# A transformer block and an RWKV block on one core: the first modulation taken tile by tile of its output, with seven input products walking along behind it

## The chip, the cores and the metric

The kernel runs on one core of a Trainium2 chip. The metric is the device time of one execution in microseconds (us); the figures are medians of several runs. The engines work side by side and meet only at semaphores: TensorE (PE), VectorE (DVE), ScalarE (ACT), GpSimd (POOL) and the queue of SyncE (SP), which issues nearly all loads.

## The reference, cut to what matters

Two blocks are computed one after the other on x of 512 tokens by 1024 channels. What the change touches is the opening of the first block and two later places:

```python
mod = c @ w_ada + b_ada                       # 1024 -> 6 * 1024, one row
sh_a, sc_a, gt_a, sh_m, sc_m, gt_m = split(mod, 6)
h = rmsnorm(x, g_mix) * (1 + sc_a) + sh_a
z = h @ w_in                                  # q, keys, values, gates, latents, merge gates
...                                           # two attentions, merge, x = x + gt_a * (y @ w_out)
h = rmsnorm(x, g_mlp) * (1 + sc_m) + sh_m
x = x + gt_m * (square(relu(h @ w_fc1)) @ w_fc2)
x = rmsnorm(x, g_final)                       # then the second block, which ends in a rmsnorm too
```

## The kernel before

Everything is kept transposed: a tile is 128 channels by 512 tokens, and h has eight of them (KT = 8). A product in float32 precision is made of three fast ones: each operand is split into a rounded high part and the rest. `three` (L757) issues the three matmuls for one 128-row tile of h (high by high, low by high, high by low weight: L763, L764, L765), so one product over eight tiles is 24 matmuls.

**The loads.** All weights come in blocks of 128 x 1024 floats (512 KB), in the order written in `weight_blocks()` (the list BLOCKS), through a ring of four buffers `raw` (NRAW = 4). SP issues them one by one in that order (L661). Ahead of each issue it waits until the block four places back has been used, and a block whose buffer isn't free holds up all blocks behind it. A block of kind "split" is used when POOL has made its low part. A "raw" block of the modulation, ("ada", s, k), is used when DVE has taken it.

**The splitting.** For each "split" block ACT copies `raw` to `whi` (L1296) and POOL then computes `wlo = raw - whi` (L680). There are two places in whi and wlo (NHL = 2), so ACT waits until TensorE is done with the product two places back.

**The modulation.** c times w_ada is done on DVE: `ada_take(s, k)` (L1751 for k = 0, L1754 after) multiplies the k-th block of section s by a column of c and adds it to a sum of 128 x 1024. When all eight are in, `ada(s)` on TensorE (L786) adds the 128 partitions by eight one-column matmuls, and `ada_done(s)` (L1759) adds the bias. Sections 0 and 1 (shift and scale of the first norm) come first of all loads, sixteen blocks. Only when both are complete are the eight tiles of h made: DVE multiplies (L1736), ACT rounds to the high part (L1331), DVE subtracts for the low part (`low`, L1717). Sections 2 and 3 are loaded one block beside each input product, 4 and 5 beside the sixteen merge gates.

**The front.** The list FRONT writes out the order of the sixteen input products z (128 output channels each; three of them, INSIDE, come inside the first attention), of the eight pieces ("ck", kv, q) that run over the compressed keys and values (L939), and of the small steps between. TensorE then starts the first attention ("CS", L855).

**The first MLP.** Its products are fc1 and fc2, in four chunks of eight; in the order of the weights chunk 0 of fc1 comes first, then chunk 1 of fc1. For each tile m of fc1 ACT does, in this order, the relu into sq (L1335), the high part of the weights of tile m + 2 (`weights_ahead(SPLIT_AT[what] + 2)`), and the high part of the hidden tile m (`high`, L1331). DVE squares (L1943) and makes the low part (L1717). Nothing but split blocks is loaded there.

**The end.** DVE scales the eight tiles of x (L1977), and SP stores all of them by one DMA once the last is ready (L667).

## Time and profile before

| | |
|---|---|
| median of 3 runs | 2230.45 us (2228.89 to 2232.15) |
| the profiled execution | 2229.57 us, its span 2227.8 us |
| mean granted clock of TensorE | 0.973 |
| TensorE busy | 2094.4 us, 94% |
| first product of h starts | 44.77 us |
| first attention starts | 172.16 us |
| HBM read | 178.27 MB |

A time in a row is its start in us from the start of the span, and behind it the duration. A line with "xN" merges N instructions. In brackets stands how long the engine had been idle before, and what ended that. The profiled execution is 0.9 us shorter than the median.

### The profile page before, as it was taken

How to read it: one execution, taken by the hardware profiler on the slowest of the kernel's cores; microseconds unless marked ns; L12 is line 12 of the kernel's file. 1: busy time of each engine (PE TensorE's matmuls, PEld its weight loads, DVE VectorE, ACT ScalarE, POOL GpSimd, SP SyncE). 2: the span in 40 equal slices, each digit the busy share in tenths (PEclk: the TensorE clock that was granted, in tenths of full speed). 3: DMA queues.
4: the chain of work that ended last, by engine and by line, in shares of the span. 5: the costliest groups of instructions: out<-in, count | busy, mean ns of one | idle time of the engine just before them, and what ended most of it. 6: DMA issues, size and time to landing. Idle time of an engine off the chain costs nothing. (4 is left out here: it accounts for less than half of the span.)

```text
span 2227.8 us, 35971 instructions
## 1 busy us (share of the span) xinstructions
PE 2094.4 (94%) x14896; PEld 1642.6 (74%) x14896; DVE 1154.6 (52%) x1803; ACT 785.7 (35%) x1292; POOL 731.4 (33%) x347
## 2 busy tenths in 40 slices
PE   6898889999899999989999999999999998999997
PEld 5785566887688888767767777776777786888885
DVE  6426775332652342736678767767713456523322
ACT  2335656223332232442333333333334333322321
POOL 0321020444344444443232233223233443444442
PEclk9989999999999999989999999999999999999998
DMA  7541011533233333331111111111132432333331
GB/s 263 180 140 39 30 48 48 182 121 95 69 101 95 95 95 95 93 106 42 33 44 46 35 33 48 43 35 40 45 110 75 133 95 76 91 95 98 95 95 57
DMA packets 51456, 186.88 MB, mean 84 GB/s; under 512 B 5728, under 2 KB 6880, under 8 KB 50784
## 3 DMA queue, kind: packets, MB, share of 16 engines
q1 hardware_dynamic: 47520, 174.49, 25.1%
q10 hardware_dynamic: 3776, 10.09, 1.3%
q8 instruction: 120, 1.97, 0.4%
q14 instruction: 40, 0.33, 0.0%
HBM read 178.27 MB, written 6.29 MB: 83 GB/s over the span
## 5 line engine op out<-in xcount | busy, mean ns | idle before, releaser
L680 POOL TENSOR_TENSOR wlo<-raw,whi 128x1024 fp32r<-128x1024 f32 x266 | 644.0, 2422 | 1323.7 <-ACT whi L1296 1323.6
L763 PE MATMUL psum<-ah,whi 128*128 128x512 f32 x1288 | 539.0, 419 | 28.1 <-POOL wlo L680 16.6
L764 PE MATMUL psum<-ah,whi 128*128 128x512 f32 x1288 | 512.8, 398 | 0.0
L765 PE MATMUL psum<-ah,wlo 128*128 128x512 f32 x1288 | 511.6, 397 | 0.0
L1296 ACT ACTIVATE whi<-raw 128x1024 fp32r<-128x1024 f32 x266 | 280.1, 1053 | 367.6 <-PE psum L765 304.6
L763 PEld LDWEIGHTS psum<-ah,whi 128*128 128x128 f32 x1288 | 247.3, 192 | 102.5 <-POOL wlo L680 27.0
L765 PEld LDWEIGHTS psum<-ah,wlo 128*128 128x128 f32 x1288 | 247.7, 192 | 55.1
L764 PEld LDWEIGHTS psum<-ah,whi 128*128 128x128 f32 x1288 | 248.1, 193 | 43.6 <-issue 0.2
L2006 DVE SCALAR_TENSOR_TENSOR x<-upad,vec,x 128x512 f32<-128x512 f32 x240 | 210.7, 878 | 5.1
L763 PE MATMUL psum<-hidden,whi 128*128 128x512 f32 x536 | 213.1, 398 | 0.0
L765 PE MATMUL psum<-hidden,wlo 128*128 128x512 f32 x536 | 212.7, 397 | 0.0
L764 PE MATMUL psum<-hidden,whi 128*128 128x512 f32 x536 | 212.6, 397 | 0.0
L1717 DVE SCALAR_TENSOR_TENSOR hidden<-tmp,hidden 128x512 fp32r<-128x512 f32 x72 | 154.1, 2140 | 48.9 <-ACT hidden L1331 48.9
L765 PEld LDWEIGHTS psum<-hidden,wlo 128*128 128x128 f32 x536 | 101.2, 189 | 24.7
L764 PEld LDWEIGHTS psum<-hidden,whi 128*128 128x128 f32 x536 | 101.3, 189 | 24.5
L763 PEld LDWEIGHTS psum<-hidden,whi 128*128 128x128 f32 x536 | 101.3, 189 | 24.4
L1335 ACT ACTIVATE sq<-psum 128x512 f32<-128x512 f32 (+2 forms) x88 | 49.3, 574 | 195.2 <-PE psum L765 194.6
L1943 DVE TENSOR_TENSOR tmp<-sq 128x512 f32<-128x512 f32 x64 | 48.7, 761 | 104.9 <-ACT sq L1335 102.2
L1951 DVE TENSOR_TENSOR x<-psum,x 128x512 f32<-128x512 f32 x32 | 22.1, 692 | 142.2 <-PE psum L765 142.2
L1953 DVE SCALAR_TENSOR_TENSOR x<-psum,mod,x 128x512 f32<-128x512 f32 x32 | 24.0, 750 | 116.4 <-PE psum L765 116.3
L1428 ACT ACTIVATE sm<-sm,stat 128x128 f32<-128x128 f32 (+3 forms) x96 | 53.2, 555 | 41.8 <-DVE stat L1858 41.4
L1171 PEld LDWEIGHTS psum<-iy,ip 64*64 64x64 f32 x1280 | 40.8, 134 | 30.1 <-issue 30.1
(340 smaller groups left out, 2851.2 us busy)
## 6 DMA issues: line engine op xcount, KB each, us to landing
raw<-in_w SPq DMA_DIRECT2D x322, 512.0 KB, 3.6
x<-in_x SPq DMA_DIRECT2D x1, 2048.0 KB, 8.2
x_kept<-x ACTq DMA_DIRECT2D x1, 2048.0 KB, 9.4
ao_kept<-ao ACTq DMA_DIRECT2D x8, 256.0 KB, 2.2
aof<-ao_kept ACTq DMA_DIRECT2D x1, 2048.0 KB, 12.2
x<-x_kept ACTq DMA_DIRECT2D x1, 2048.0 KB, 9.1
out<-x SPq DMA_DIRECT2D x1, 2048.0 KB, 6.3
lwt<-in_lw ACTq DMA_DIRECT2D x8, 128.0 KB, 2.1
```

The costliest lines, as they stand in the source:

```text
L680: pool.tensor_tensor(wlo[:, s % NHL, :], raw_of(SPLITS[s]), whi[:, s % NHL, :].bitcast(F32), ALU.subtract).then_inc(lo_done, 1)
L763: pe.matmul(dst, wh, h_, start=first, stop=False)
L764: pe.matmul(dst, wh, l_, start=False, stop=False)
L765: return pe.matmul(dst, wl, h_, start=False, stop=last)
L1171: mm = pe.matmul(b[own, t * CH:t * CH + CH], ip[hh][own, t, :], iy[hh][own, t, :], start=True, stop=True)
L1296: act.activation(whi[:, s % NHL, :], raw_of(SPLITS[s]), ACT.Copy).then_inc(hi_done, 1)
L1335: emptied_by(act.activation(dst, bank(name) if src is None else src, kw.pop("func", ACT.Copy), **kw), name)
L1428: act.activation(probs[:, u % PROBS[tag], 0:w], probs[:, u % PROBS[tag], 0:w], ACT.Exp, bias=st[:, u % PROBS[tag], 0:1], scale=-1.0, accum ...
L1717: dve.scalar_tensor_tensor(dst_lo, tmp[:, n % NTMP, :], bias, dst_hi.bitcast(F32), ALU.add, ALU.subtract).then_inc(hl_ready, 1)
L1943: dve.tensor_tensor(slot(("hid", n, c, m)), sq[:, e % 2, :], sq[:, e % 2, :], ALU.mult).then_inc(pre_split, 1)
L1953: emptied_by(dve.scalar_tensor_tensor(x[:, m, :], bank(what), gate(m), x[:, m, :], ALU.mult, ALU.add), what)
L2006: ins = dve.scalar_tensor_tensor(acc, src, tap, acc, ALU.mult, ALU.add)
```

## The change

The sixteen blocks of sections 0 and 1 are cut another way: block ("mod", m, half) holds, for output tile m, four of the eight k tiles of both shift and scale. `take_mod` works on 128 x 256, and each tile m of h is made as soon as its own shift and scale are known. For the first three tiles (BY_PE) the second half isn't taken by DVE: TensorE multiplies those weights by the columns of c itself (`sum_mod`). Seven input products (AHEAD) have places for their weights (`hi_weight` and `lo_weight`, `place`: whi's two and five more in the room of later buffers) and go along h, tile by tile (`ahead`); their blocks are loaded between those of mod. POOL multiplies x by the spread-out root (into spread_x), ACT applies shift and scale. Section 2 is loaded beside the products of FRONT, 3 and 4 beside the gates, and 5 beside chunk 0 of fc1. x is loaded by four DMAs, the constants' vector by two, and the output is stored by eight. FRONT has a new order.

```diff
-FRONT = [("z", 4), ("z", 5), ("z", 11), ("bkv", 0), ("z", 12), ("bkv", 1), ("ck", 0, 0), ("z", 13), ("ck", 0, 1), ("z", 14), ("ck", 0, 2),
-         ("z", 15), ("ck", 0, 3), ("z", 10), ("ck", 1, 0), ("z", 7), ("ss", "cq"), ("ck", 1, 1), ("z", 9), ("root", "cq"), ("ck", 1, 2),
-         ("z", 6), ("norm", "cq"), ("ck", 1, 3), ("z", 8), ("kc",), ("gt",), ("vt", 0), ("vt", 1), ("ss", "ckv"), ("ada", 2), ("vc",), ("z", 0),
-         ("root", "ckv"), ("norm", "ckv")]
+AHEAD = [("z", 11), ("z", 4), ("z", 12), ("z", 5), ("z", 13), ("z", 14), ("z", 15)]
+FRONT = [("z", 10), ("bkv", 0), ("z", 7), ("bkv", 1), ("ck", 0, 0), ("ss", "cq"), ("ck", 0, 1), ("z", 9), ("root", "cq"), ("ck", 0, 2), ("ck", 0, 3),
+         ("z", 6), ("norm", "cq"), ("ck", 1, 0), ("ck", 1, 1), ("z", 8), ("ss", "ckv"), ("ck", 1, 2), ("kc",), ("root", "ckv"), ("ck", 1, 3),
+         ("gt",), ("norm", "ckv"), ("vt", 0), ("vt", 1), ("z", 0), ("vc",)]
 INSIDE = [("z", 1), ("z", 2), ("z", 3)]
 Q_PARTS = {2 * TT * i + q: (f, 2 * q, 2 * q + 2) for i, f in enumerate(INSIDE) for q in range(4)}
 CK_PARTS = LP // 4
-Z_ORDER = [f for f in FRONT if f[0] == "z"] + INSIDE
+Z_LATE = [f for f in FRONT if f[0] == "z"] + INSIDE
 def ada_beside(f):
-    n = Z_ORDER.index(f)
-    return "ada", 2 + n // KT, n % KT
+    n = Z_LATE.index(f)
+    return [("ada", 2, n)] if n < KT else []
+BY_PE = 3
...
+def mod_count(m):
+    return KT * m - KT // 2 * min(m, BY_PE)
+def begun(m):
+    return min(m + 2, len(AHEAD))
...
 def weight_blocks():
-    out = [("raw", ("ada", s, k)) for s in range(2) for k in range(KT)]
+    out = []
+    for m in range(KT):
+        out += [("raw", ("mod", m, half)) for half in range(2)]
+        out += [("split", f) for f in AHEAD[begun(m - 1) if m else 0:begun(m)]]
     for f in FRONT + INSIDE:
         if f[0] == "z":
-            out += [("split", f), ("raw", ada_beside(f))]
+            out += [("split", f)] + [("raw", what) for what in ada_beside(f)]
         elif f[0] == "ck":
             out.append(("raw", f))
     out += [("split", ("uq", i)) for i in range(MH // 2)] + [("split", ("uk",)), ("split", ("uv",))]
     for m in range(16):
-        out += [("split", ("gate", m)), ("raw", ("ada", 4 + m // KT, m % KT))]
+        out += [("split", ("gate", m)), ("raw", ("ada", 3 + m // KT, m % KT))]
...
-    return [("split", (f"fc{half}", n, c, m)) for half, c in mlp_order() for m in range(KT)]
+    out = []
+    for half, c in mlp_order():
+        for m in range(KT):
+            out += [("split", (f"fc{half}", n, c, m))] + ([("raw", ("ada", 5, m))] if (n, half, c) == (1, 1, 0) else [])
+    return out
...
+def place(s):
+    return s if s < len(AHEAD) else (s - len(AHEAD)) % NHL
+def place_before(s):
+    return s - NHL if s >= len(AHEAD) + NHL else s - len(AHEAD)
...
-            sp.dma_start(vec[:, :], vec_in).then_inc(vec_loaded, 16)
-            sp.dma_start(x[:, :, :], x_in.rearrange("p (k s) -> p k s", k=KT)).then_inc(x_loaded, 16)
+            first = VEC["g_cq"]
             sp.dma_start(eye_ones[:, :], io["eye_ones"]).then_inc(const_loaded["eye_ones"], 16)
+            for i in range(KT // 2):
+                sp.dma_start(x[:, 2 * i:2 * i + 2, :].rearrange("p k s -> p (k s)"), x_in[:, 2 * i * S:2 * i * S + 2 * S]).then_inc(x_loaded[i], 16)
+                if i == 2:
+                    sp.dma_start(vec[:, 0:first], vec_in[:, 0:first]).then_inc(vec_loaded, 16)
             raws = 0
             for b, (kind, what) in enumerate(BLOCKS):
                 if b >= NRAW:
@@ -653,19 +704,26 @@
                         sp.wait_ge(lo_done, SPLIT_AT[old] + 1)
                     elif old[0] == "ada":
                         sp.wait_ge(ada_used, ADA_AT[old] + 1)
+                    elif old[0] == "mod":
+                        if old[2] == 1 and old[1] < BY_PE:
+                            sp.wait_ge(mod_summed, old[1] + 1)
+                        else:
+                            sp.wait_ge(mod_taken, mod_count(old[1]) + 4 * old[2] + 4)
                     elif old[0] == "ck" and old[2] < CK_PARTS - 1:
                         raws += 1
                         sp.wait_ge(raw_used, raws)
                     else:
                         wait_filled(sp, ("ckh", old[1], 1))
                 sp.dma_start(raw[:, b % NRAW, :], w_in[b]).then_inc(w_loaded[b % NRAW], 16)
-                if what == ("ada", 1, KT - 1):
+                if what == ("mod", KT - 1, 1):
+                    sp.dma_start(vec[:, first:], vec_in[:, first:]).then_inc(vec_rest_loaded, 16)
                     for n, t in (("rope", rope), ("causal", causal), ("cmpb", cmpb), ("alibi", alibi)):
                         dst = {"cmpb": "p a b -> p (a b)"}.get(n)
                         sp.dma_start(t.rearrange(dst) if dst else t[:, :], io[n]).then_inc(const_loaded[n], 16)
-            sp.wait_ge(xn_ready, 2 * KT)
-            sp.dma_start(out.rearrange("p (k s) -> p k s", k=KT), x[:, :, :]).then_inc(stored, 16)
-            sp.wait_ge(stored, 16)
+            for k in range(KT):
+                sp.wait_ge(xn_ready, KT + k + 1)
+                sp.dma_start(out[:, k * S:k * S + S], x[:, k, :]).then_inc(stored, 16)
+            sp.wait_ge(stored, 16 * KT)
...
+            wait_emptied(pool, ("rb", "mix"))
+            for m in range(KT):
+                pool.tensor_tensor(spread_x[m], x[:, m, :], sq_sum[:, 1, :], ALU.mult).then_inc(x_scaled, 1)
+                weights_ahead(min(m, len(AHEAD) - 1))
...
+            def sum_mod(m):
+                if m < BY_PE:
+                    wait_loaded(pe, ("mod", m, 1))
+                    for i in range(2):
+                        for kk in range(KT // 2):
+                            pe.matmul(psum[:, OBANK, 2 * m + i:2 * m + i + 1], raw_of(("mod", m, 1))[:, (2 * kk + i) * P:(2 * kk + i) * P + P],
+                                      vcol("c", KT // 2 + kk), start=(i, kk) == (0, 0), stop=False, skip_group_check=True)
+                pe.wait_ge(mod_taken, mod_count(m + 1))
+                for i in range(2):
+                    mm = pe.matmul(psum[:, OBANK, 2 * m + i:2 * m + i + 1], mod_sum[m % 2][:, i * P:i * P + P], ones[:, 0:1],
+                                   start=m >= BY_PE, stop=True, skip_group_check=m < BY_PE)
+                mm.then_inc(mod_summed, 1)
+            def ahead(e, k):
+                name = AHEAD[e]
+                if k == 0:
+                    pe.wait_ge(lo_done, SPLIT_AT[name] + 1)
+                    free(name)
+                pe.wait_ge(hl_ready, EVENT["mix", k] + 1)
+                mm = three(bank(name), place(SPLIT_AT[name]), slice(k * P, k * P + P), ah, k, k == 0, k == KT - 1)
+                if k == KT - 1:
+                    assert FILL[name] == fills[0], name
+                    fills[0] += 1
+                    mm.then_inc(filled, 1)
+            pe.wait_ge(const_loaded["eye_ones"], 16)
             pe.wait_ge(vec_loaded, 16)
-            pe.wait_ge(const_loaded["eye_ones"], 16)
-            sum_squares("mix")
-            ada(0)
+            sum_total("mix")
             spread("mix")
-            ada(1)
+            sum_mod(0)
+            for m in range(KT):
+                had = begun(m - 1) if m else begun(m)
+                for e in range(had):
+                    ahead(e, m)
+                    if e == 1 and m + 1 < KT:
+                        sum_mod(m + 1)
+                for e in range(had, begun(m)):
+                    for k in range(m + 1):
+                        ahead(e, k)
+            pe.wait_ge(vec_rest_loaded, 16)
...
-            act.wait_ge(x_loaded, 16)
-            squares("mix", x, lambda k: None)
+            act.wait_ge(const_loaded["eye_ones"], 16)
+            act.activation(rs[:, 2 * TT:2 * TT + 1], ones[:, 0:1], ACT.Sqrt)
+            squares("mix", x, lambda k: act.wait_ge(x_loaded[k // 2], 16))
             root("mix")
-            weights_ahead(NHL - 1)
-            act.wait_ge(modg_ready, 1)
-            for k in range(KT):
-                high(("mix", k), ah[:, 0, k, :], bias=mod[:, k:k + 1])
+            weights_ahead(0)
+            empty(("rb", "mix"), sq_sum[:, 1, :])
+            weights_ahead(1)
+            for m in range(KT):
+                n = EVENT["mix", m]
+                act.wait_ge(x_scaled, m + 1)
+                act.wait_ge(mod_ready, 2 * m + 2)
+                if n >= NTMP:
+                    act.wait_ge(hl_ready, n - NTMP + 1)
+                act.activation(tmp[:, n % NTMP, :], spread_x[m], ACT.Identity, bias=mod[:, m:m + 1], scale=modg[:, m:m + 1]).then_inc(pre_split, 1)
+                high(("mix", m), ah[:, 0, m, :])
+                weights_ahead(begun(m + 1) - 1)
...
+            def take_mod(m, k):
+                if k % 4 == 0:
+                    wait_loaded(dve, ("mod", m, k // 4))
+                w, total = raw_of(("mod", m, k // 4))[:, k % 4 * 2 * P:k % 4 * 2 * P + 2 * P], mod_sum[m % 2]
+                if k == 0:
+                    if m >= 2:
+                        dve.wait_ge(mod_summed, m - 1)
+                    ins = dve.tensor_scalar(total, w, vcol("c", k), None, ALU.mult)
+                else:
+                    dve.wait_ge(mod_taken, mod_count(m) + k)
+                    ins = dve.scalar_tensor_tensor(total, w, vcol("c", k), total, ALU.mult, ALU.add)
+                ins.then_inc(mod_taken, 1)
+            def mod_tile(m):
+                dve.wait_ge(mod_summed, m + 1)
+                both = psum[:, OBANK, 2 * m:2 * m + 2]
+                dve.tensor_tensor(mod[:, m:m + 1], both[:, 0:1], vcol("b_ada", m), ALU.add).then_inc(mod_ready, 1)
+                dve.scalar_tensor_tensor(modg[:, m:m + 1], both[:, 1:2], mod[:, KT + m:KT + m + 1], vcol("g_mix", m), ALU.add,
+                                         ALU.mult).then_inc(mod_ready, 1)
             dve.wait_ge(vec_loaded, 16)
+            step(dve.tensor_scalar(mod[:, KT:2 * KT], vcol("b_ada", KT, KT), 1.0, None, ALU.add))
+            for k in range(1, KT):
+                add_square("mix", k)
             for k in range(KT):
-                ada_take(0, k)
-            mean_square("mix", D)
-            for k in range(KT):
-                ada_take(1, k)
-                if k == 2:
-                    inverse_root("mix")
-            ada_done(0)
-            ada_done(1)
-            wait_emptied(dve, ("ada", 1))
-            dve.scalar_tensor_tensor(modg[:, 0:KT], mod[:, KT:2 * KT], 1.0, vcol("g_mix", 0, KT), ALU.add,
-                                     ALU.mult).then_inc(modg_ready, 1)
-            dve.wait_ge(modg_ready, 1)
-            normalize_tiles("mix", x, lambda k: modg[:, k:k + 1], ah, 0, KT, lambda k: mod[:, k:k + 1])
+                if k == 4:
+                    mean_square("mix", D)
+                if k < 4 or not BY_PE:
+                    take_mod(0, k)
+            inverse_root("mix")
+            for m in range(KT):
+                if m == 0:
+                    mod_tile(m)
+                for k in range(KT if m + 1 < KT else 0):
+                    if k < 4 or m + 1 >= BY_PE:
+                        take_mod(m + 1, k)
+                    if m and k == 1:
+                        mod_tile(m)
+                    if k == 4:
+                        low(("mix", m), ah[:, 0, m, :], ah[:, 1, m, :])
+                if m == KT - 1:
+                    mod_tile(m)
+                    low(("mix", m), ah[:, 0, m, :], ah[:, 1, m, :])
+            dve.wait_ge(vec_rest_loaded, 16)
...
+                            if (n, c) == (1, 0):
+                                ada_take(5, m)
+                            elif (n, c, m) == (1, 1, 1):
+                                ada_done(5)
+                                wait_emptied(dve, ("ada", 5))
```

`hi_weight(n)` is `whi[:, n]` for n under 2 and one of five extra places above; `lo_weight` likewise. In `mlp(1, ...)` the square and `low` stand just ahead of the added `ada_take(5, m)`.

## Rows read from the trace of the kernel before

**Rows 1.** Page, first part: busy time, share of the span, instructions.

```profile
PE 2094.4 (94%) x14896; PEld 1642.6 (74%) x14896; DVE 1154.6 (52%) x1803; ACT 785.7 (35%) x1292; POOL 731.4 (33%) x347
```

**Rows 2.** Timeline of the opening: start, duration, engine, line, operation [idle before].

```profile
9.40 1.15 ACT L1322 ACTIVATE sq<-x 128x512 f32<-128x512 f32 x2 [7.38 <-DMA x<-in_x]
...
12.19 5.45 DVE L1754 SCALAR_TENSOR_TENSOR sm<-raw,vec,sm 128x1024 f32<-128x1024 f32 x4 [0.39 <-DMA raw<-in_w]
...
27.84 2.07 PE L838 MATMUL psum<-eye_ones,rs 128*128 128x128 f32 x8 [0.47 <-DVE rs L1707]
...
44.77 0.77 PE L763 MATMUL psum<-ah,whi 128*128 128x512 f32 x1 [4.96 <-DVE ah L1717]
```

**Rows 3.** Timeline of TensorE, from the eighth input product to the first attention.

```profile
100.22 0.50 PE L763 MATMUL psum<-ah,whi 128*128 128x512 f32 x1
...
141.03 1.90 PE L939 MATMUL psum<-bkv,raw 128*128 128x62 f32 x16
...
152.97 3.21 PE L815 MATMUL psum<-eye_ones,sq 128*128 128x1 f32 x16 [2.75 <-ACT sq L1322]
156.04 3.55 PE L786 MATMUL psum<-eye_ones,sm 128*128 128x1 f32 x16
...
172.16 1.92 PE L855 MATMUL psum<-kcT,qT 64*128 64x31 f32 x16
```

**Rows 4.** Timeline of TensorE, the sums of section 3.

```profile
290.32 1.95 PE L786 MATMUL psum<-eye_ones,sq_sum 128*128 128x1 f32 x16
```

**Rows 5.** Groups by form: line, engine, shapes, count | busy us, mean ns of one.

```profile
L1736 DVE SCALAR_TENSOR_TENSOR tmp<-x,modg,psum 128x512 f32<-128x512 f32 x16 | 11.7, 741 | 2.3 <-PE psum L838 2.2
...
L2143 DVE TENSOR_TENSOR ip<-psum,rw 128x256 f32<-128x256 f32 x80 | 32.1, 423 | 34.7 <-PE psum L1166 33.9
```

**Rows 6.** The same groups, for POOL.

```profile
L703 POOL TENSOR_TENSOR ah<-tmp,ah 128x512 fp32r<-128x512 f32 x8 | 10.0, 1292 | 0.0
```

**Rows 7.** Timeline in the front: a split block's load with the ada block behind it.

```profile
83.06 2.36 POOL L680 TENSOR_TENSOR wlo<-raw,whi 128x1024 fp32r<-128x1024 f32 x1 [7.94 <-ACT whi L1296]
83.18 3.33 DVE L1754 SCALAR_TENSOR_TENSOR sm<-raw,vec,sm 128x1024 f32<-128x1024 f32 x1 [11.29 <-DMA raw<-in_w]
85.55 7.77 SPq L661 DMA_DIRECT2D raw<-in_w  x4
89.17 1.06 ACT L1296 ACTIVATE whi<-raw 128x1024 fp32r<-128x1024 f32 x1 [4.75 <-DMA raw<-in_w]
...
90.45 3.32 DVE L1754 SCALAR_TENSOR_TENSOR sm<-raw,vec,sm 128x1024 f32<-128x1024 f32 x1 [3.94 <-DMA raw<-in_w]
```

**Rows 8.** Windows: length, busy us of PE (matmuls), PEld, DVE, ACT, POOL, clock, DMA.

```profile
584.70:622.80 38.10, 38.10 (x168) 31.57 (x169) 22.96 (x15) 13.02 (x19) 17.11 (x7) 1.00 0.34 98
```

**Rows 9.** Timeline of fc1's chunk 0, DVE.

```profile
582.77 2.43 DVE L1717 SCALAR_TENSOR_TENSOR hidden<-tmp,hidden 128x512 fp32r<-128x512 f32 x1 [0.71 <-ACT hidden L1331]
...
592.64 2.47 DVE L1717 SCALAR_TENSOR_TENSOR hidden<-tmp,hidden 128x512 fp32r<-128x512 f32 x1 [0.77 <-ACT hidden L1331]
```

**Rows 10.** The same stretch, ACT.

```profile
591.03 1.05 ACT L1296 ACTIVATE whi<-raw 128x1024 fp32r<-128x1024 f32 x1
591.98 0.62 ACT L1331 ACTIVATE hidden<-tmp 128x512 fp32r<-128x512 f32 x1
```

**Rows 11.** The same stretch, POOL.

```profile
582.30 5.16 POOL L680 TENSOR_TENSOR wlo<-raw,whi 128x1024 fp32r<-128x1024 f32 x2 [20.20 <-ACT whi L1296]
592.16 2.39 POOL L680 TENSOR_TENSOR wlo<-raw,whi 128x1024 fp32r<-128x1024 f32 x1 [4.70 <-ACT whi L1296]
```

**Rows 12.** The same stretch, TensorE: tile 2 of fc1 starts.

```profile
584.70 0.50 PE L763 MATMUL psum<-ah,whi 128*128 128x512 f32 x1 [2.09 <-POOL wlo L680]
```

**Rows 13.** Timeline of the end.

```profile
2215.73 5.35 DVE L1977 SCALAR_TENSOR_TENSOR x<-x,vec,psum 128x512 f32<-128x512 f32 x8 [2.23 <-PE psum L838]
...
2221.11 0.35 SPq L667 DMA_DIRECT2D out<-x  x1
```

**Rows 14.** DMA issues: count, KB each, median us from issue to landing.

```profile
ao_kept<-ao ACTq DMA_DIRECT2D x8, 256.0 KB, 2.2
...
out<-x SPq DMA_DIRECT2D x1, 2048.0 KB, 6.3
```

More of the change, by code:

```diff
@@ L265, in bank_order @@
 def bank_order():
-    out = [("ss", "mix"), ("ada", 0), ("rb", "mix"), ("ada", 1)]
+    out = [("ss", "mix"), ("rb", "mix")] + AHEAD
     for f in FRONT:
@@ L444, in build_program @@
         modg = sb("modg", [P, 2 * KT])
+        sb("to_line", [P, 32])
         psum = ctx.enter_context(nc.psum_tensor("psum", [P, 8, S], F32))
@@ L480, in build_program @@
                 stat2 = sb("stat2", [P, PROBS["mla"], 4], F32, mla)
+        spread_x = [qT[:, i, :] for i in range(4)] + [ksd[:, i, :] for i in range(G)] + [kwd[:, i, :] for i in range(G)]
+        mod_sum = [mod_sums[:, i, :] for i in range(2)]
         turned_nsa = [pt[:, i, :] for i in range(TURNED["nsa"])]
@@ L887, in attention @@
                         for k in range(k0, k1):
-                            mm = three(bank(what), n % NHL, slice(k * P, k * P + P), ah, k, k == 0, k == KT - 1)
+                            mm = three(bank(what), place(n), slice(k * P, k * P + P), ah, k, k == 0, k == KT - 1)
                         if k1 == KT:
@@ L1009, in _ @@
             attention("nsa", NSA_UNITS, (sm, turned_nsa, nsa_scores, nsa_values))
-            ada(3)
+            ada(2)
             for h in range(MH):
@@ L1021, in _ @@
                 for k in range(2):
-                    mm = three(bank(("uv", t)), s % NHL, slice(k * S, k * S + S), cqh[:, :, :, t * P:t * P + P], 3 + k,
+                    mm = three(bank(("uv", t)), place(s), slice(k * S, k * S + S), cqh[:, :, :, t * P:t * P + P], 3 + k,
                                k == 0, k == 1, a_moving=False)
@@ L1043, in _ @@
                 if m == 8:
-                    ada(4)
+                    ada(3)
             pe.wait_ge(o_empty, H // 2 + MH // 2)
@@ L1049, in _ @@
                 if m == 0:
-                    ada(5)
+                    ada(4)
             for m in range(KT):
@@ L1273, in _ @@
                         pe.wait_ge(hl_ready, EVENT["early", k] + 1)
-                    mm = three(bank(what), SPLIT_AT[what] % NHL, slice(k * P, k * P + P), hidden[1], k, k == 0, k == KT - 1)
+                    mm = three(bank(what), place(SPLIT_AT[what]), slice(k * P, k * P + P), hidden[1], k, k == 0, k == KT - 1)
                 assert FILL[what] == fills[0], what
@@ L1465, in _ @@
                 if m == 0:
-                    wait_filled(act, ("ada", 5))
-                    at = 2 * TT + [n for n, _ in NORMS].index("mix")
-                    wait_emptied(act, ("rb", "mix"))
-                    act.activation(rs[:, at + 3:at + 4], rs[:, at:at + 1], ACT.Sqrt)
+                    wait_filled(act, ("ada", 4))
+                    act.activation(rs[:, 2 * TT:2 * TT + 1], ones[:, 0:1], ACT.Sqrt)
                 else:
@@ L1780, in _ @@
                 if kind == "z":
-                    ada_take(*ada_beside(f)[1:])
-                elif kind == "ada":
-                    ada_done(f[1])
+                    for what in ada_beside(f):
+                        ada_take(*what[1:])
                 elif kind == "bkv":
@@ L2278, in block_of @@
     w_in = w["w_in"]
+    if kind == "mod":
+        m, k0 = what[1], 4 * what[2]
+        parts_of = [w["w_ada"][k * P:k * P + P, s * D + m * P:s * D + m * P + P] for k in range(k0, k0 + 4) for s in range(2)]
+        return np.concatenate(parts_of, 1)
     if kind == "ada":
```

87 lines of the change are left out of this document (49 added, 38 removed).

## The prediction

> **What bounds the kernel now.** I read the page first: TensorE is busy 94% of the span [rows 1], so a change pays only where TensorE stands still or runs at its lower clock, and costs wherever it makes TensorE wait anew. Then the timeline of the opening: the first product of h starts at 44.77 us [rows 2]. Behind it lies a front of thirteen input products; the eighth starts at 100.22, after seven products and four ck pieces, and the attention at 172.16 [rows 3]. The reader should see that 44.8 us pass almost without useful TensorE work, and that the last 71.9 us of the front hold six products and four ck pieces. A product takes 38.1/7 = 5.44 us at full clock (168 matmuls in that window, TensorE busy throughout) [rows 8], a ck piece 1.90 [rows 3]: 32.7 + 7.6 = 40.3 us of 71.9; the rest is sums, transposes, idle time and the lower clock. Last, because section 5 moves there, the stretch of fc1's chunk 0 [rows 8 to 12]: TensorE is never idle from 584.70 to 622.80, at full clock. There nothing can be won and anything can be lost.
>
> **The first sums.** DVE's chain of 128 x 1024 takes goes at 5.45/4 = 1.36 us a block [rows 2]. A 128 x 256 take isn't in the trace; a 128 x 256 operation takes 0.42, a 128 x 512 one 0.74 [rows 5], a 128 x 1024 one about 1.3, so I take 0.47, and 0.53 from one to the next of a chain. Eight are 4.0 us per tile, four 1.9. On TensorE 8 one-column matmuls take 3.55 us at the lower clock [rows 3] and 1.95 at the higher [rows 4]; `sum_mod` has ten for the first three tiles (4.4 us, as TensorE has hardly worked and goes at the lower clock, like the spread of 2.07 us [rows 2]) and two after (0.5).
>
> What the change doesn't show at once is POOL. A DVE operation that takes both inputs from SBUF stands still while POOL works: the take at 83.18 needs 3.33 us instead of about 1.3 and ends 1.1 us after POOL's [rows 7]; `low` needs 2.43 and 2.47 beside POOL's 2.39 [rows 9, 11]. POOL in turn waits for the running DVE operation (two lows in 5.16) [rows 11]. So they alternate, and the change gives POOL eight multiplications of 128 x 512 (1.29 each [rows 6]) and seven lows (2.39) in just this stretch, 27 us in all.
>
> **The walk along h.** Squares run from 9.4 us before [rows 2]; now x comes in four parts, and the squares and DVE's seven adds (0.77 each) end at about 11.4. Total on TensorE 1.7, root 0.8, spread 2.07: 16.1. Then `sum_mod(0)` 4.4: 20.6. Scale and shift 0.35, ACT 1.4: 22.4. `low` of tile 0 is behind four takes of tile 1, and these alternate with POOL's tile 0 and 1, low 1, tile 2, low 2, tile 3: tile 0 is ready at about 32. From here each tile is a closed chain: two products' matmuls of tile m on TensorE (six, 2.6 us at the lower clock, 1.4 at the higher), `sum_mod(m+1)`, scale and shift 0.35, ACT 1.4, `low` 0.7. For tiles 1 and 2 that is 2.6 + 4.4 + 0.35 + 1.4 + 0.9 = 9.7 each: 41.5 and 51. Tiles 3 and 4 need eight takes by DVE and stand beside lows of POOL: 4.0 + 0.74 + 0.35 + 3.7 = 8.8 each: 60 and 68.6. From there TensorE has a backlog (24 matmuls, then 30, at 38.1/168 = 0.227 us: 5.4 and 6.8, with the next tile's six and the sum, 7.3 and 8.7): the matmuls of tile 7 start at about 91, and 21 of them (4.8) end the seven products at 96. Without any alternation (tile 0 at 23.4, 33, 42.6, 48.5, 53.5, then the same backlog) tile 7 would start at 75. The rows show that DVE is held each time, so I take 91; both ends stay for the range.
>
> **The rest of the front.** Six products 32.7, eight ck pieces 15.2, the 40 small matmul halves of the squares at 1.95/16 = 4.9, two spreads 2, transposes and small products about 4, one wait for squares as now 2.8 [rows 3], one emptying of a bank 1: 63 us. Loads hide behind this: a pair lands in 4.9 us (below), and there is one ada block to a product and none to a ck. The sum of section 3 (3.55 [rows 3]) leaves the front. So the attention starts at 91 + 4.8 + 63 = 159 instead of 172.2: 13 us won; with 75, 29; with tile 7 ten late, 3.
>
> **The end.** Now 6.3 us pass after the issue at 2221.11 [rows 13, 14]. With eight stores only the last 256 KB are left then; such a store landed in 2.2 us [rows 14]. Eight issues of 0.35 lie under DVE's 5.35. Won: 4 us, at the least 2 if they queue up.
> The Trainium skill speaks against that (DMA: Bandwidth & Descriptors, "Bandwidth"): transfers of at least 1 MiB for 75% of peak. By an estimate between its 64 KB and 1 MB figures, about 240 GB/s, the 2 MB would need 8.7 us from the first tile on and 2 us would be won; no run here shows 256 KB stores back to back.
>
> **Section 5 beside fc1, the large term.** Its blocks go through the same ring of four, one behind each block of fc1's chunk 0. Block fc1(m+3) can't be issued before ada(m+2), and that waits until DVE has taken ada(m). DVE takes it behind `low` of hidden tile m. That needs ACT's `high(m)`, and ACT makes the high part of the weights of tile m+2 first: 591.03, then 591.98 [rows 10]. So there is a closed loop: high part of weights k, then `high(k-2)`, `low(k-2)`, the take of ada(k-2), issue of ada(k) and fc1(k+1), landing, high part of weights k+1. Its length: 1.05 for the high part; POOL's low starts 0.1 later, 2.39, and holds `low` until 0.56 after its end (592.16 + 2.39 = 594.55; 592.64 + 2.47 = 595.11) [rows 9 to 11]; take 1.3; two loads, of which the second is wanted: SP issues the pair at 85.55, the first is in use at 89.17, the second at 90.45, so 4.9 [rows 7]. Sum 1.05 + 0.1 + 2.39 + 0.56 + 1.3 + 4.9 = 10.3 us, against 5.44 of TensorE's work for a product. Nothing covers it: the two products whose weights are ready are used up at once.
> The first turn: `low` 0 ends at 585.20 [rows 9], take 0 at 585.9. Six turns lead to take 6: 647.9. Then the ninth weight (that one is behind no ada): 3.65 for the load, 1.05, 0.1, 2.39: 655.1. Take 7 ends at about 657, and `ada(5)`, which TensorE has ahead of that product, needs it and 2 to 3.5 us: 660. Before, the tenth product started at 584.70 + 38.1 = 622.8 [rows 8, 12]. Lost: 37 us. Bounds: if `low` is never held and the pair lands a us sooner, the loop is 7.5 and the loss 20; if take 7 and the clock come out badly, 42. I take 37, as all rows of this stretch hold `low`.
>
> **Moved at no cost.** Sections 3 and 4 stay beside the gates, in the same order and with the same sum tiles; only the names shift. Inside the attention two ada blocks instead of three. The second norm's scale is made a few us later, under the `on`/`om` products. The pre-loaded square root lies under the wait for x.
>
> **Sum.** Against the execution of 2229.6 us: -13 - 4 + 37 = +20, 2249.6; it was 0.9 below the median, so 2250 as a median.
>
> **Rivals.**
> A. The loop in fc1 doesn't close, because the blocks needed are already there (if ACT's order or the ring's were other than I read it). For it: the same ada-beside-a-split pattern stands beside the gates and in the front without such a loop. Against: there DVE's takes wait for no product. Then the loss is only `ada(5)`, 2: -13 - 4 + 2 = 2215. This one is on the other side, and decides as soon as the loop is below 5.4 us. Chance 0.10.
> B. The loop closes, but DVE isn't held in the opening: -29 - 4 + 37 = +4, 2234. Chance 0.12.
> C. The loop closes at 7.5: -13 - 4 + 20 = +3, 2233. Chance 0.08. For it: DMA is otherwise idle there.
> D. The opening brings nothing, since the chain per tile is longer (all early products at the lower clock, takes held longer): 0 - 4 + 39, 2265. Chance 0.10.
> My forecast 0.60.
>
> **How the numbers follow.** A measurement of this kernel tells 0.2%, 4.5 us, from no change. Slower by more: my forecast, D, and 0.08 of B and C: 0.78. Same: 0.09 of B and C. Faster: A and the rest, 0.13. The range reaches from B and C with a little more won in front, 2226, to D with a little more, 2266; A is mostly left out. The likeliest case alone is 2240 to 2260.
>
> **What would show it.** In fc1's chunk 0: TensorE idle some 5 us before each of tiles 3 to 9, released by POOL's low, ACT's high part waiting for the load, a pitch near 10.3 us of L680. In the opening: DVE's takes of 0.5 us and some of 1.5 to 2.9; tile 7's matmuls near 91; the attention at 155 to 163; section 5's sum near 658. At the end: last store landing near 2.3 us. I'm wrong if TensorE's wait in fc1 is under 2 us a tile, or if the attention starts before 145 or after 170.

## The result, and the profile after

The changed kernel takes 2246.41 us (2242.95 to 2247.25, 4 runs) against 2229.67 us (2228.43 to 2232.15, 4 runs) for the kernel before: a ratio of 1.0071, 95% interval [1.0053, 1.0088]. It is slower by 16.7 us. The forecast was 2250 us (2226 to 2266). The profiled execution took 2242.95 us, its span is 2241.1 us, 13.3 us above the span before. One execution of experiment 3 took 4008.55 us and two of experiment 7 over 6300; their medians below are those of the other executions, so 2208.51 us stands here for the 2208.89 of the recorded texts.

The page of the changed kernel, its first lines, to be held against [rows 1]: TensorE is busy 6.9 us less, in a longer span.

```profile
span 2241.1 us, 36042 instructions
...
PE 2087.5 (93%) x14888; PEld 1644.3 (73%) x14888; DVE 1155.2 (52%) x1851; ACT 790.4 (35%) x1301; POOL 742.2 (33%) x355
```

**The opening** (timeline of the changed kernel; start, duration, engine, line):

```profile
8.77 5.47 DVE L1805 TENSOR_TENSOR sq_sum<-sq_sum,sq 128x512 f32<-128x512 f32 x7
...
14.54 1.52 DVE L1876 SCALAR_TENSOR_TENSOR mod_sums<-raw,vec,mod_sums 128x256 f32<-128x256 f32 x3
...
18.79 3.41 PE L1015 MATMUL psum<-vec,raw 128*128 128x1 f32 x16
...
22.07 0.99 PE L1019 MATMUL psum<-eye_ones,mod_sums 128*128 128x1 f32 x4
...
24.47 2.39 POOL L738 TENSOR_TENSOR wlo<-raw,whi 128x1024 fp32r<-128x1024 f32 x1
24.69 4.37 DVE L1876 SCALAR_TENSOR_TENSOR mod_sums<-raw,vec,mod_sums 128x256 f32<-128x256 f32 x3
28.98 0.68 DVE L1819 SCALAR_TENSOR_TENSOR ah<-tmp,ah 128x512 fp32r<-128x512 f32 x1
...
87.78 0.69 DVE L1819 SCALAR_TENSOR_TENSOR ah<-tmp,ah 128x512 fp32r<-128x512 f32 x1 [1.60 <-ACT ah L1426]
```

Three takes need 1.52 us while POOL is idle and 4.37 beside POOL: DVE is held, as the forecast has it. The eight tiles of h become ready at 29.7, 39.4, 47.9, 56.0, 64.0, 72.5, 79.8 and 88.5 us. The forecast had 32, 41.5, 51, 60, 68.6 and, for the last, 91.

**The rest of the front** (timeline of TensorE and ACT; in brackets the idle time before and what ended it), against [rows 3]:

```profile
138.81 1.06 ACT L1391 ACTIVATE whi<-raw 128x1024 fp32r<-128x1024 f32 x1 [4.80 <-DMA raw<-in_w]
139.88 2.44 ACT L1492 ACTIVATE kwd<-psum 64x512 f32<-64x512 f32 x4
142.35 1.15 ACT L1417 ACTIVATE sq<-zd 128x512 f32<-128x512 f32 x2
...
143.12 3.54 PE L876 MATMUL psum<-eye_ones,sq 128*128 128x1 f32 x16 [5.64 <-ACT sq L1417]
146.53 3.65 PE L1000 MATMUL psum<-bkv,raw 128*128 128x62 f32 x16
...
150.82 3.62 PE L1000 MATMUL psum<-bkv,raw 128*128 128x62 f32 x16
...
154.94 2.08 PE L899 MATMUL psum<-eye_ones,rs 128*128 128x128 f32 x8
...
165.53 1.08 PE L916 MATMUL psum<-kcT,qT 64*128 64x31 f32 x16 [0.66 <-ACT vc L1430]
```

TensorE stands 5.64 us in front of ckv's sum of squares. ACT waits for the weights of z 0, then empties the bank of z 8, and only then squares. Behind that wait the small matmuls go at half speed (1.2 GHz): a ck piece 3.65 us instead of 1.90. The attention starts at 165.53 us, 6.6 us earlier than before; the forecast was 13. By fc1's first product (559.29 instead of 569.89 us) the lead is 10.6. Of the last 4 us, 2.9 are won in the first 11 us of the attention. Before, it started at the lower clock, behind a wait and a spread: its first group of matmuls took 1.92 us [rows 3]. Now it takes 1.08, as a product (z 0) ends just ahead of it; the first `kwd` group of 256 columns starts at 176.16 instead of 185.70. The rest comes later, and experiment 1 gives 1.5 us to the unused tensor (fc1 starts at 560.77 without it).

**fc1's chunk 0**, the large term (timeline of one turn of the loop, and TensorE's and DVE's rows at its end), against [rows 8 to 12]:

```profile
592.64 1.06 ACT L1391 ACTIVATE whi<-raw 128x1024 fp32r<-128x1024 f32 x1 [9.31 <-DMA raw<-in_w]
593.60 0.61 ACT L1426 ACTIVATE hidden<-tmp 128x512 fp32r<-128x512 f32 x1
593.77 2.34 POOL L738 TENSOR_TENSOR wlo<-raw,whi 128x1024 fp32r<-128x1024 f32 x1 [9.03 <-ACT whi L1391]
...
594.25 2.42 DVE L1819 SCALAR_TENSOR_TENSOR hidden<-tmp,hidden 128x512 fp32r<-128x512 f32 x1 [7.16 <-ACT hidden L1426]
596.59 1.27 DVE L1856 SCALAR_TENSOR_TENSOR sq_sum<-raw,vec,sq_sum 128x1024 f32<-128x1024 f32 x1
...
602.68 1.06 ACT L1391 ACTIVATE whi<-raw 128x1024 fp32r<-128x1024 f32 x1 [7.97 <-DMA raw<-in_w]
...
606.21 0.79 PE L824 MATMUL psum<-ah,whi 128*128 128x512 f32 x1 [2.88 <-POOL wlo L738]
...
645.90 3.35 DVE L1856 SCALAR_TENSOR_TENSOR sq_sum<-raw,vec,sq_sum 128x1024 f32<-128x1024 f32 x1
...
649.40 3.55 PE L847 MATMUL psum<-eye_ones,sq_sum 128*128 128x1 f32 x16 [5.42 <-DVE sq_sum L1856]
```

From one high part of weights to the next 10.04 us pass, and ACT's idle time ends by a load each time. TensorE then stands 2.8 to 4.0 us a turn, not the 5 of the forecast, since behind each wait the product goes largely at the lower clock and takes about 7 us instead of 5.44. The window of the changed kernel from POOL's second low part to the one behind section 5's sum:

```profile
582.40:662.30 79.90, 56.86 (x194) 44.46 (x194) 33.00 (x23) 16.61 (x25) 18.89 (x8) 0.81 0.32 106
```

TensorE idles 23 us in it, its mean granted clock is 0.81, and DMA is busy a third of the time. The low part at 662.30 was at 630.24 before; the two rows, first the one before:

```profile
630.24 2.39 POOL L680 TENSOR_TENSOR wlo<-raw,whi 128x1024 fp32r<-128x1024 f32 x1 [3.05 <-ACT whi L1296]
```
```profile
662.30 2.39 POOL L738 TENSOR_TENSOR wlo<-raw,whi 128x1024 fp32r<-128x1024 f32 x1 [14.13 <-ACT whi L1391]
```

With the lead of 10.6 us, the stretch costs 32.1 + 10.6 = 42.7 us.

**The end** (timeline, and the row of the output's DMA), against [rows 13, 14]:

```profile
2233.12 5.36 DVE L2114 SCALAR_TENSOR_TENSOR x<-x,vec,psum 128x512 f32<-128x512 f32 x8 [2.23 <-PE psum L899]
2233.90 4.94 SPq L725 DMA_DIRECT2D out<-x  x8
...
out<-x SPq DMA_DIRECT2D x8, 256.0 KB, 2.2
```

From the first scaled tile to the end of the span it is 8.0 us instead of 12.1: 4 won.

**What is left over.** -10.6 + 42.7 - 4.1 is +28.0, but the spans differ by +13.3. So between POOL's 662.30 and the final scaling the changed kernel is 14.7 us faster than the one before, and nothing in the forecast does that. Before, by the starts of POOL's low parts, 65 products over the kernel follow each other at 5.60 us and 71 at 5.44; now only one is at 5.60 and 130 at 5.44. Of the 65, 56 lie behind 662 us.

### The profile page after: what moved, and what is told of

Same layout as the page of the kernel before. It is cut to its first block and busy times, and to the rows that moved or that the text cites. A ratio compares the mean times of both kernels' runs of the same rounds, so it can differ in the third digit from the quotient of the medians.

```text
span 2241.1 us, 36042 instructions
## 1 busy us (share of the span) xinstructions
PE 2087.5 (93%) x14888; PEld 1644.3 (73%) x14888; DVE 1155.2 (52%) x1851; ACT 790.4 (35%) x1301; POOL 742.2 (33%) x355
## 5 line engine op out<-in xcount | busy, mean ns | idle before, releaser
L738 POOL TENSOR_TENSOR wlo<-raw,whi 128x1024 fp32r<-128x1024 f32 x261 | 631.9, 2422 | 1290.3 <-ACT whi L1391 1290.3
L824 PE MATMUL psum<-ah,whi 128*128 128x512 f32 x1248 | 527.3, 422 | 49.2 <-POOL wlo L738 28.7
L825 PE MATMUL psum<-ah,whi 128*128 128x512 f32 x1248 | 499.1, 400 | 0.0
L826 PE MATMUL psum<-ah,wlo 128*128 128x512 f32 x1248 | 498.0, 399 | 0.0
L1391 ACT ACTIVATE whi<-raw 128x1024 fp32r<-128x1024 f32 x261 | 274.8, 1053 | 379.8 <-PE psum L826 295.1
L824 PEld LDWEIGHTS psum<-ah,whi 128*128 128x128 f32 x1248 | 241.3, 193 | 124.0 <-POOL wlo L738 35.8
L826 PEld LDWEIGHTS psum<-ah,wlo 128*128 128x128 f32 x1248 | 241.5, 193 | 54.3
L825 PEld LDWEIGHTS psum<-ah,whi 128*128 128x128 f32 x1248 | 242.6, 194 | 42.6 <-issue 0.2
L824 PE MATMUL psum<-hidden,whi 128*128 128x512 f32 x536 | 209.7, 391 | 0.1
L825 PE MATMUL psum<-hidden,whi 128*128 128x512 f32 x536 | 209.1, 390 | 0.0
## 6 DMA issues: line engine op xcount, KB each, us to landing
aof<-ao_kept ACTq DMA_DIRECT2D x1, 2048.0 KB, 10.6
```

The lines of the kernel that those rows point to most:

```text
L738: pool.tensor_tensor(lo_weight(place(s)), raw_of(SPLITS[s]), hi_weight(place(s)).bitcast(F32), ALU.subtract).then_inc(lo_done, 1)
L824: pe.matmul(dst, wh, h_, start=first, stop=False)
L825: pe.matmul(dst, wh, l_, start=False, stop=False)
L826: return pe.matmul(dst, wl, h_, start=False, stop=last)
L1391: act.activation(hi_weight(place(s)), raw_of(SPLITS[s]), ACT.Copy).then_inc(hi_done, 1)
```

## The experiments

All ratios are to the kernel before, run on the same chip.

**1 and 2. The unused tensor.** The diff adds a tensor that nothing uses. One kernel is the changed one without it, the other the kernel before with it alone:

```
-        sb("to_line", [P, 32])      # from the changed kernel
+        sb("to_line", [P, 32])      # into the kernel before
```

> The changed kernel without its unused tensor to_line (32 floats a partition, allocated behind the small tensors). In the traces the products that read hidden, yh and oh go at 5.60 us in the kernel before and at 5.44 in the changed one; those that read ah go at 5.44 in both. Theory P (place): the unused tensor moves every later buffer by 128 bytes, and that alone makes these products faster. Then without it they go at 5.60 again, some 90 of them, 14.6 us more: 2261. Rival R (something else in the change, or the execution): 5.44 stays, 2246.

> The kernel before with the same unused tensor at the same place and nothing else. Theory P: the products on hidden, yh and oh fall from 5.60 to 5.44, 14.6 us less: 2215. Rival R: 2230.

Without it the changed kernel takes 2254.28 us, ratio 1.0105 [1.0072, 1.0138], an interval that overlaps that of the changed kernel. With it the kernel before takes 2220.30 us, ratio 0.9941 [0.9918, 0.9964], which is clear of 1. The groups by form for the products that read `hidden` (count | busy us, mean ns of one), first the changed kernel, then the changed one without the tensor, then the kernel before with it:

```profile
L824 PE MATMUL psum<-hidden,whi 128*128 128x512 f32 x536 | 209.7, 391 | 0.1
```
```profile
L823 PE MATMUL psum<-hidden,whi 128*128 128x512 f32 x536 | 212.5, 397 | 0.0
```
```profile
L764 PE MATMUL psum<-hidden,whi 128*128 128x512 f32 x536 | 209.5, 391 | 0.1
```

So the tensor moves what lies behind it in SBUF, and the products that stream from there go 3% faster: from the start of one of their matmuls to the next it is 227 ns instead of 233 (each lasts longer than that, as they overlap). `ah`, `whi` and `wlo` lie ahead of the tensor and don't move. The products on `ah`, with weights from the same `whi` and `wlo`, go at 228 ns in all of these kernels, so it is the streamed buffer that counts. 65 products by 0.16 us are 10.4 us; the two pairs of spans differ by 8.4 and 13.2. Theory P holds, but at 8 to 13 us instead of its 14.6, which came from some 90 products.

Behind 662 us, where the 14.7 us lie, the traces give 8.3 us (changed kernel, without and with the tensor) and 11.5 (kernel before, without and with it). The 3 to 6 us that remain stay open; they are no more than what executions of one kernel differ by (19 of the kernel before on one chip: 2224.01 to 2234.82 us).

**3 and 4. The loop in fc1.** Experiment 3 changes only DVE's order: section 5's takes go ahead of `low`, two ahead of TensorE.

```
+                            if (n, c) == (1, 0):
+                                for k in range(2) if m == 0 else [m + 1] if m + 1 < KT else []:
+                                    ada_take(5, k)
...
-                            if (n, c) == (1, 0):
-                                ada_take(5, m)
```

Experiment 4 leaves DVE alone and has ACT make `high(m)` before the high part of the next weights in chunk 0:

```
+                            first = (n, c) == (1, 0)
+                            if first:
+                                high(("hid", n, c, m), hidden[c % 2][:, 0, m, :])
...
-                            high(("hid", n, c, m), hidden[c % 2][:, 0, m, :])
+                            if not first:
+                                high(("hid", n, c, m), hidden[c % 2][:, 0, m, :])
```

> The changed kernel, with the takes of section 5 moved up in DVE's order: two ahead of fc1's first tile, then the take of block m+1 ahead of tile m's square, so that none waits for a hidden tile's low part of its own turn. Loads, their order and the ring are unchanged. Theory L (the closed loop over the ring, ACT's order and DVE's low): the wait from one weight's high part to the next is spread over three tiles (10.1/3 = 3.4 us, under the 5.44 of a product), TensorE no longer waits, and of the 42.7 us lost between fc1's start and the same point of its second chunk only the sum of section 5 (2 us) stays: 2206. Rival M (the ring of four is simply too short with two blocks to a tile, wherever the takes stand): over half of the loss stays, 2225 or more.

> The changed kernel, with ACT's order in fc1's chunk 0 turned round: the high part of hidden tile m first, then that of the weights of tile m+2. DVE's order and the ring are unchanged. Theory L: the loop then needs about 11.6 us for two tiles (1.05 + 0.5 relu + square held by POOL until 4.1 + 0.6 + 0.7 + 1.3 + 4.9), 5.8 each, hardly over TensorE's 5.44; 5 to 8 of the 42.7 us stay: 2209 to 2213. Rival M: no change, 2246.

2208.51 us, ratio 0.9883 [0.9851, 0.9915], and 2214.81 us, ratio 0.9922 [0.9896, 0.9947]. POOL's low parts and the window of experiment 3, the same stretch:

```profile
584.21 2.39 POOL L738 TENSOR_TENSOR wlo<-raw,whi 128x1024 fp32r<-128x1024 f32 x1 [6.36 <-ACT whi L1391]
589.65 2.39 POOL L738 TENSOR_TENSOR wlo<-raw,whi 128x1024 fp32r<-128x1024 f32 x1 [3.05 <-ACT whi L1391]
...
616.85 2.41 POOL L738 TENSOR_TENSOR wlo<-raw,whi 128x1024 fp32r<-128x1024 f32 x1 [3.05 <-ACT whi L1391]
624.14 2.39 POOL L738 TENSOR_TENSOR wlo<-raw,whi 128x1024 fp32r<-128x1024 f32 x1 [4.88 <-ACT whi L1391]
```
```profile
572.70:624.10 51.40, 49.31 (x219) 40.59 (x218) 35.83 (x24) 18.65 (x28) 21.89 (x9) 0.97 0.54 166
```

The pitch is TensorE's 5.44 us, with the same blocks, takes and products; DMA's share goes from 0.32 to 0.54. The low part that stood at 662.30 is at 624.14. Section 5 itself costs 7.29 - 5.44 = 1.85 us, its sum. Of the lead of 10.9 us at fc1's first product (559.01) 6.1 is left at 624.14, so 4.8 of the 42.7 us stay: the sum, and 3 us in the chunk's first products, which no run takes apart.

In experiment 4 some 11 us stay, where 5 to 8 were expected, and its time is 2 us above the range. Its trace is also 5.3 us late at the attention (170.79), where nothing is edited: single executions of one front can differ by that much. Opening the loop at either of two places removes most of the loss (37.9 and 31.6 us by the medians), so the cause is the closed chain, and neither the bytes nor the work beside it.

**5. The wait in front of ckv's sum.** On top of experiment 3, in the front's order:

```
- ("ck", 1, 1), ("z", 8), ("ss", "ckv"), ("ck", 1, 2)
+ ("ck", 1, 1), ("ss", "ckv"), ("z", 8), ("ck", 1, 2)
```

> The kernel with section 5's takes two ahead (2208.89 us), and in the front the sum of squares for ckv ahead of the product (z, 8) instead of behind it. Theory W (the rest of the front is longer than I worked out because TensorE stood 5.64 us in front of that sum, behind ACT's evacuation of z 8, and then went at the lower clock: ck pieces of 3.65 and 3.62 us instead of 1.90): the wait is gone, the ck pieces behind it take about 1.9, attention starts 6 to 9 us earlier, 2200 to 2204 us. Rival V (TensorE would stand there anyway, since the weights of z 8 or the next raw block come late, and the clock falls with it): the wait moves in front of z 8, 2207 us or more.

2199.45 us, ratio 0.9857 [0.984, 0.9873]. The timeline of TensorE:

```profile
134.65 3.48 PE L876 MATMUL psum<-eye_ones,sq 128*128 128x1 f32 x16 [2.96 <-ACT sq L1417]
...
145.23 1.89 PE L1000 MATMUL psum<-bkv,raw 128*128 128x62 f32 x16
146.96 0.61 PE L1077 MATMUL psum<-hid,vec 128*128 128x62 f32 x4
147.41 1.95 PE L1000 MATMUL psum<-bkv,raw 128*128 128x62 f32 x16
...
158.71 1.08 PE L916 MATMUL psum<-kcT,qT 64*128 64x31 f32 x16 [0.66 <-ACT vc L1430]
```

The wait is 2.96 instead of 5.31 us (5.64 in the changed kernel), so half of it stays. But now a product stands behind it. Eight of its matmuls go at the lower clock, then it is back, and the small matmuls that follow go at 1.89 and 1.95 us. The attention starts at 158.71 instead of 165.38: 6.7 won, of which the wait is 2.4 and the clock the larger part. That is the 6 to 9 us of theory W, though the wait that it said would be gone is halved only, and 2199.45 lies half a us under its range. The wait didn't move in front of z 8, so V falls. The ratios of experiments 3 and 5 overlap at their edges; it is the trace that decides.

**6. One store instead of eight.** In the changed kernel:

```
-            for k in range(KT):
-                sp.wait_ge(xn_ready, KT + k + 1)
-                sp.dma_start(out[:, k * S:k * S + S], x[:, k, :]).then_inc(stored, 16)
+            sp.wait_ge(xn_ready, 2 * KT)
+            sp.dma_start(out.rearrange("p (k s) -> p k s", k=KT), x[:, :, :]).then_inc(stored, 16)
```

> The changed kernel with its eight output stores of 256 KB put back to the one of 2 MB, behind the last tile. Theory S (the end's 4.2 us are won by stores that go while DVE still works): from the start of the final scaling to the end 12 us again instead of 7.9, 2250 to 2251 us as a median (+4.2). Rival (by the Trainium skill, DMA: Bandwidth & Descriptors, Bandwidth, the large transfer goes at the better rate, so that most is given back): 2248 us or less.

2248.65 us, ratio 1.0083 [1.0066, 1.0101]. Its span ends at 2245.4:

```profile
2233.36 5.36 DVE L2113 SCALAR_TENSOR_TENSOR x<-x,vec,psum 128x512 f32<-128x512 f32 x8 [2.15 <-PE psum L898]
...
2238.74 0.35 SPq L724 DMA_DIRECT2D out<-x  x1
...
out<-x SPq DMA_DIRECT2D x1, 2048.0 KB, 6.3
```

From the first scaled tile to the end it is 12.0 us against 8.0. The medians differ by 2.2 only, which alone would not decide between S and its rival; the trace does. The eight stores win 4 us here. The 2 us worked out beside the Trainium skill (DMA: Bandwidth & Descriptors, "Bandwidth") were too little: the eight stores of 256 KB, one every 0.7 us, landed in 2.0 to 2.2 us each, so they didn't queue up.

**7. POOL's low parts cut in the opening.** In the changed kernel only 128 of 1024 columns of the first seven low parts are made; the other 896 stay zero, so most of the low terms of seven products are left out.

```
+                    w = 128 if s < len(AHEAD) else D
+                    pool.tensor_tensor(lo_weight(place(s))[:, :w], raw_of(SPLITS[s])[:, :w], ...
...
+            for s in range(len(AHEAD)):
+                pool.memset(lo_weight(place(s))[:, 128:].bitcast(F32), 0.0)
```

> The changed kernel with POOL's low parts of the seven weights of the opening made for 128 of 1024 columns only (the other 896 are left at zero: that part of the product's low terms is left out, ahead of POOL's first wait). So about 14 us of POOL's 27 beside DVE's takes are gone, and nothing else changes. Theory H (DVE stands still while POOL works, and this sets the pitch of the walk along h): the last tile's low part 8 to 12 us earlier than 88.5, and the whole at 2234 to 2238 us. Rival B (the chain goes by TensorE, ACT and the loads, DVE's held takes lie beside it): at most 3 us earlier, 2243 us or more.

2236.64 us, ratio 1.0023 [1.0008, 1.0038], 9.8 us less than the changed kernel. The three takes that stood beside POOL, and the last tile's low part:

```profile
24.45 1.53 DVE L1879 SCALAR_TENSOR_TENSOR mod_sums<-raw,vec,mod_sums 128x256 f32<-128x256 f32 x3
...
77.71 0.69 DVE L1822 SCALAR_TENSOR_TENSOR ah<-tmp,ah 128x512 fp32r<-128x512 f32 x1 [1.60 <-ACT ah L1429]
```

The same takes need 1.53 us instead of 4.37. The last low part starts at 77.71 instead of 87.78 us, 10 us earlier for 14 us of POOL's work taken away; the attention starts 7.0 earlier (158.51). So theory H holds and B falls: POOL's work is worth 10 us of the walk, 3.1 up to tile 0 and 7 behind it, where the pitch falls from 8.4 to 7.4 us a tile. The rest of the pitch lies elsewhere. TensorE also has the low parts of its weights sooner in this kernel; how much of the 10 us is that, and how much DVE's held takes, isn't separated. The Trainium skill (SBUF — State Buffer, "SBUF: two separate sides") says that the two engines share a pair of ports as an exclusive lock, and that DVE with two SBUF inputs takes it against a GpSimd instruction that reads SBUF. The rows agree: 4.37 us for takes of 1.52, beside a POOL operation of 2.39.

**8. All first sums on DVE.** `BY_PE = 0` instead of 3, on top of experiment 3.

> The kernel with section 5's takes two ahead (2208.89 us), and all of the first section's sums on DVE (BY_PE = 0), none half by TensorE. Theory D (the walk is set by DVE, held by POOL: four more takes are 2.1 us ahead of POOL's start and 4.4 to 5.7 us each beside POOL, against 3.4 us of one-column matmuls saved): tile 0 three us earlier, tiles 1 and 2 one to two later each, 2208 to 2213 us. Theory T (the walk of the first tiles is set by TensorE's one-column matmuls at the lower clock): 10 us earlier, 2199 to 2203 us.

2206.14 us, ratio 0.9889 [0.9874, 0.9904]; the last tile's low part:

```profile
86.31 0.69 DVE L1819 SCALAR_TENSOR_TENSOR ah<-tmp,ah 128x512 fp32r<-128x512 f32 x1 [1.60 <-ACT ah L1426]
```

The ratio is the same as that of experiment 3 within its interval, and the attention starts at 165.51 as against 165.38. The last tile is 1.35 us earlier, which isn't a gain: experiment 6, whose opening isn't touched, has it at 86.20. The median lies between the two ranges, 2 us below D's and 3 above T's. T's 10 us are out. D is right that little changes, but not in its first term: tile 0's low part starts at 30.59 instead of 28.99, 1.6 us later and not three earlier. TensorE's half sums bring nothing that these runs show, so that part of the change could be dropped.

**9 and 10. Which shift it is.** In the layout of the built programs `oh` and `hidden` 0 begin at byte 117888 of a partition before (460 x 256 + 128) and at 118016 (461 x 256) in the changed kernel; `yh`, `aoh` and `hidden` 1 lie at 128 past, and at 0 past, a multiple of 256 in the same way, and `ah` at a multiple of 256 in both. Two kernels put other sizes before them:

```
+        sb("to_line", [P, 64])      # experiment 9, 256 bytes
+        sb("to_line", [P, 16])      # experiment 10, 64 bytes
```

> The kernel before with an unused 256-byte tensor where the change has its 128-byte one. The shared streamed operands (oh, yh, hidden) then begin at 118144 bytes of a partition instead of 117888 (both 128 past a multiple of 256); the 128-byte one puts them at 118016, a multiple of 256. Theory A (what costs is a start 128 bytes past a multiple of 256): products there at 5.60 us as before, no gain, 2229 to 2232 us. Rival N (any shift away from where they lay helps, by what they meet at the same address or in the same bank of memory): 5.44 us, 2215 to 2221 us.

> The kernel before with an unused 64-byte tensor in the same place: the streamed operands begin at 117952, 192 bytes past a multiple of 256. Theory A (a row of 2048 bytes that doesn't begin at a multiple of 256 costs one step more): products at 5.60 us, 2229 to 2232 us. Rival N (any other place helps): 2215 to 2221 us.

2228.93 us, ratio 1.0003 [0.9989, 1.0018], and 2230.49 us, ratio 1.0003 [0.999, 1.0017]. 66 and 64 products go at 5.60 us. The same group as above, for 256 and for 64 bytes:

```profile
L764 PE MATMUL psum<-hidden,whi 128*128 128x512 f32 x536 | 213.0, 397 | 0.0
```
```profile
L764 PE MATMUL psum<-hidden,whi 128*128 128x512 f32 x536 | 212.4, 396 | 0.0
```

Starts at 128 and at 192 past a multiple of 256 cost the same, and a start at the multiple doesn't. Theory A stands, N falls. Other offsets weren't tried. Why the chip does that, no run shows.

**11. vec behind the adds.** On top of experiment 5, DVE's wait for `vec` stands behind the seven adds.

```
-            dve.wait_ge(vec_loaded, 16)
-            step(dve.tensor_scalar(mod[:, KT:2 * KT], vcol("b_ada", KT, KT), 1.0, None, ALU.add))
             for k in range(1, KT):
                 add_square("mix", k)
+            dve.wait_ge(vec_loaded, 16)
+            step(dve.tensor_scalar(mod[:, KT:2 * KT], vcol("b_ada", KT, KT), 1.0, None, ALU.add))
```

> The best kernel so far (section 5's takes two ahead, ckv's sum ahead of z 8: 0.9857 of before, 2199.45 us), and DVE's wait for vec behind the seven adds of the squares instead of ahead of them. Theory E (the opening is a chain from its first add, which stood until vec landed at 8.57 us): the adds end 1.5 to 2 us earlier than 14.2, and so do the attention and the end: 2197 to 2198 us. Rival (the takes then wait for vec's or the first block's landing, or ACT's two slots hold the squares): same as 2199.5 within 0.5 us.

2197.75 us, ratio 0.9853 [0.9835, 0.987]. In its timeline the adds start at 6.66 instead of 8.77:

```profile
6.66 2.29 DVE L1805 TENSOR_TENSOR sq_sum<-sq_sum,sq 128x512 f32<-128x512 f32 x3 [6.66 <-ACT sq L1417]
9.10 3.08 DVE L1805 TENSOR_TENSOR sq_sum<-sq_sum,sq 128x512 f32<-128x512 f32 x4 [0.15 <-ACT sq L1417]
```

The adds end 2.1 us earlier (12.2 instead of 14.3), as theory E has it; only 1.05 is left of it at the attention (157.66 against 158.71). The median is 1.7 us lower, but the ratios of experiments 5 and 11 overlap and the profiled execution is 3.0 us longer, so a gain for the whole kernel isn't measured. This is the fastest version here: 1.5% faster than the kernel before, and 2.2% faster than the changed one.

## Why the prediction was right

The time, 2246.41 us, is 3.6 below the forecast, and the case is the one I gave 0.60. That it comes so near is luck in part: forecast were -13, +37 and -4, measured are -10.6, +42.7 and -4.1, and -14.7 that I didn't have.

- **The walk along h.** Right in its mechanism, as far as experiment 7 shows it, and in most terms: `sum_mod(0)` 4.4 us as forecast, the last tile at 88.5 instead of 91. Two errors cancelled, which is luck: the adds end at 14.2, not 11.4, mostly since DVE's first instruction waits for `vec`, which I had left out of the chain (without that wait they end at 12.2, experiment 11); and from `sum_mod(0)` to tile 0 DVE and POOL alternate for 6.6 us (23.1 to 29.7), not 11.4. From tile 0 on the pitch is 8.4 us on the mean, as forecast. Rival B is out.
- **The rest of the front.** 63 us forecast, 72 measured (88.5 + 4.8 to 165.5). This is the term that was mis-sized. I took one wait of 2.8 us "as now" and the full clock for the small pieces. The wait is 5.64, as in the new order ACT has z 8's bank and the weights of z 0 ahead of the squares, and behind it the rows go at 1.2 GHz: 3.5 us more for two ck pieces, 1.6 for the sum, 1.0 for the spread, 0.9 for the turning behind it. So 6.6 us won at the attention instead of 13. Experiment 5 gives 6.7 back. And I put nothing on the attention's own first 11 us, which are 2.9 us shorter now, mostly by the clock.
- **The loop in fc1.** The chain I named closes, and its turn takes 10.04 to 10.2 us (10.3 forecast), with one of 11.4. Experiments 3 and 4 each open it and remove 37.9 and 31.6 us. TensorE's wait in it is 2.8 to 4.0 us and not 5, because I priced the product at the full clock; the loop is longer than either, so this cost nothing. (By its own rows take 0 ends at 585.20 + 1.3 = 586.5, not 585.9.) The loss is 42.7 instead of 37: the product behind section 5's sum starts at 652.80, which in the times of before is 663.4 and not 660, and it goes at the lower clock at first, 2 us more. Rivals A and C are out.
- **The end.** 4 forecast, 4.1 measured, confirmed by experiment 6.
- **Missing.** `sb("to_line", [P, 32])` stood in the diff, and I priced it at nothing without saying so. It is 8 to 13 us of gain, and without that luck the time would have been 4 us above the forecast instead of 4 below. Without it the changed kernel is at 2254.28 us.

## What to carry to other kernels

A take that only needs its load belongs ahead of whatever waits for computed data on the same engine: behind it, it ties the ring's next load to the product, and the ring becomes a closed chain whose length is the sum of all its members. Such a chain is found by following one buffer from issue to release over every engine's order, and it shows as an engine idle on a DMA while DMA itself is mostly idle. When a front is reordered, price its small matmuls at the clock they will have after each wait, and put a product between a wait and a run of small ones. And an allocation that nothing uses is an edit: compare the addresses of what TensorE streams.
